# Odd output stage: the layer norm computed with channels on partitions instead of tokens on partitions

### Which function is being tuned?

```python
def _layernorm(x, g, b):
    xf = x.astype(jnp.float32)
    mu = jnp.mean(xf, axis=-1, keepdims=True)
    var = jnp.mean(jnp.square(xf - mu), axis=-1, keepdims=True)
    y = (xf - mu) * lax.rsqrt(var + EPS)
    return (y * g.astype(jnp.float32) + b.astype(jnp.float32)).astype(x.dtype)
...
    u = jax.nn.silu(_layernorm(u, ln_g, ln_b))
    return (u * jax.nn.silu(g)) @ w_out
...
    x = x + gate[:, None, :] * _rmsnorm(y, post_g[layer])
```

### Which lines change?

From tile 2 on, the tile stays with channels on partitions. VectorE adds up its 8 blocks (`sum_v`), TensorE multiplies the 128x128 result by a matrix of ones, so that each of the 128 partitions holds the sums over all channels of the 128 tokens, and VectorE subtracts the mean (`deviate`). ScalarE squares the deviations, VectorE adds up the blocks again (`sum_q`), a second product with ones gives the variances (`spread`), and VectorE scales them (`variance`). GpSimd raises the 128x128 array to the power -1/2, and VectorE multiplies the deviations by it (`norm`). SiLU reads SBUF. The 16 turns per tile are gone for tiles 2 to 15; the deviations, their squares and the small arrays have one buffer each. Within GpSimd's turn the order is now multiply, the output's norm and residual of the tile before, then the power; the loops are written out in full. The load instructions and the store wait for other events in the same sense, and are left out here.

```diff
-def odd_out(nc, st, w_hi, w_lo, o, ps_a):
+def odd_out(nc, st, w_hi, w_lo, o, ps_a, ps_b, free_at):
...
+        ps_mean, ps_var = ps_b[:, 0:P], ps_b[:, BANK:BANK + P]
+        ps_n = o.ps_n
+        dev = nt[:].rearrange("p (k t) -> p k t", t=P)
+        sq_t = nc.alloc_sbuf_tensor_at("sq_o", [P, KD, P], F32, offset=free_at)
+        junk = nc.alloc_sbuf_tensor_at("y_squares", [P, D], F32, offset=free_at + 16 * D)
+        v_sum, q_sum, var, r = [nc.alloc_sbuf_tensor_at(n, [P, P], F32, offset=free_at + 8 * D + 4 * P * i)
+                                for i, n in enumerate(("v_sum", "q_sum", "var_o", "r_o"))]
...
+        ones = st.const[:, C_ONE:C_ONE + P]
...
+        def over_keys(a):
+
+            return a[:].unsqueeze(1).broadcast_to([P, KD, P])
...
         def _(act):
             def activate(t):
-                act.wait_ge(n_turned, t + 1)
+                if t < FIRST:
+                    act.wait_ge(o.n_turned, t + 1)
+                else:
+                    act.wait_ge(n_ready, nth(t))
...
                 for k in range(KD):
-                    ins = act.activation(act_t[:, k, :], ps_n[:, k * P:(k + 1) * P], ACT.Silu,
+                    src = ps_n[:, k * P:(k + 1) * P] if t < FIRST else dev[:, k, :]
+                    ins = act.activation(act_t[:, k, :], src, ACT.Silu,
                                          scale=st.cols[:, K_LNG + k:K_LNG + k + 1], bias=st.cols[:, K_LNB + k:K_LNB + k + 1])
                 ins.then_inc(act_done, 1)
...
+            def squares(t):
+                act.wait_ge(dev_done, nth(t))
+                if t > FIRST:
+                    act.wait_ge(qsum_done, nth(t - 1))
+                act.activation(sq_t[:], dev, ACT.Square).then_inc(dev_squared, 1)
...
+            for t in range(NT):
+                if t + 1 < NT:
+                    activate(t + 1)
+                if t > 0:
+                    norm_y(t - 1)
+                if t + 2 < NT:
+                    squares(t + 2)
+                if t + 1 < NT:
+                    split(t + 1)
+            norm_y(NT - 1)
...
             def deviation(t):
-                hold(pool, st, mv_done, t + 1)
-                pool.tensor_scalar(rv[:, 0:1], mv[:, 1:2], EPS, None, ALU.add).then_inc(var_done, 1)
-                hold(pool, st, var_done, t + 1)
-                pool.tensor_tensor(rv[:, 1:2], rv[:, 0:1], st.neg_half[:, 0:1], ALU.pow).then_inc(rv_done, 1)
...
-            def tile(t, s, pair, ahead):
-                if ahead >= 2:
+                pool.wait_ge(var_ready, nth(t))
+                if t > FIRST:
+                    pool.wait_ge(n_ready, nth(t - 1))
+                pool.tensor_tensor(r[:], var[:], st.neg_half[:, 0:1].broadcast_to([P, P]), ALU.pow).then_inc(r_done, 1)
+
+            for t in range(NT):
+                if t + 1 < NT:
+                    multiply(t + 1)
+                if t > 0:
+                    rstd_y(t - 1)
+                    result(t - 1)
+                if t + 2 < NT:
                     deviation(t + 2)
...
-            over_tiles(pool, tile)
+            rstd_y(NT - 1)
+            result(NT - 1)
...
+            def sum_v(t):
+                dve.wait_ge(v_in[t % 2], 16 * (t // 2) + 16)
+                if t > FIRST:
+                    dve.wait_ge(mean_done, nth(t - 1))
+                dve.tensor_reduce(v_sum[:], vt[t % 2][:].rearrange("p k t -> p t k"), AX.X, ALU.add).then_inc(vsum_done, 1)
+
+            def deviate(t):
+                dve.wait_ge(mean_done, nth(t))
+                if t == FIRST:
+                    dve.wait_ge(o.n_turned, FIRST)
+                else:
+                    dve.wait_ge(act_done, t)
+                dve.scalar_tensor_tensor(dev, over_keys(ps_mean), -1.0 / D, vt[t % 2][:], ALU.mult, ALU.add).then_inc(dev_done, 1)
+
+            def sum_q(t):
+                dve.wait_ge(dev_squared, nth(t))
+                if t > FIRST:
+                    dve.wait_ge(var_done, nth(t - 1))
+                dve.tensor_reduce(q_sum[:], sq_t[:].rearrange("p k t -> p t k"), AX.X, ALU.add).then_inc(qsum_done, 1)
+
+            def variance(t):
+                dve.wait_ge(var_done, nth(t))
+                if t > FIRST:
+                    dve.wait_ge(r_done, nth(t - 1))
+                dve.tensor_scalar(var[:], ps_var, 1.0 / D, EPS, ALU.mult, ALU.add).then_inc(var_ready, 1)
+
             def norm(t):
-                hold(dve, st, v_turned, t + 1)
-                for n in range(2):
-                    ins = dve.bn_stats(stats[:, n, :], ps_v[:, n * BANK:(n + 1) * BANK])
-                ins.then_inc(stats_done, 1)
-                hold(dve, st, stats_done, t + 1)
-                dve.bn_aggr(mv[:], stats[:].rearrange("p a b -> p (a b)")).then_inc(mv_done, 1)
-                hold(dve, st, rv_done, t + 1)
-                hold(dve, st, n_turned, t)
-                dve.tensor_scalar(nt[:], ps_v, mv[:, 0:1], rv[:, 1:2], ALU.subtract, ALU.mult).then_inc(n_done, 1)
-
-            def split(t, s):
-                hold(dve, st, mhi_done, t + 1)
-                dve.tensor_tensor(m_lo[s][:], m_t[:], m_hi[s][:].bitcast(F32), ALU.subtract).then_inc(mlo_done, 1)
-
-            def tile(t, s, pair, ahead):
-                if ahead >= 2:
-                    norm(t + 2)
-                if ahead >= 1:
-                    split(t + 1, 1 - s)
-                hold(dve, st, ry_done, t + 1)
-                hold(dve, st, res_done, t)
-                dve.scalar_tensor_tensor(yn[:], ps_y[s], ry[:], st.gate[1][:], ALU.mult, ALU.mult).then_inc(yn_done, 1)
-
-            over_tiles(dve, tile)
+                dve.wait_ge(r_done, nth(t))
+                dve.wait_ge(dev_squared, nth(t))
+                dve.tensor_tensor(dev, dev, over_keys(r), ALU.mult).then_inc(n_ready, 1)
+
+            def split(t):
+                dve.wait_ge(mhi_done, t + 1)
+                dve.tensor_tensor(m_lo[t % 2][:], m_t[:], m_hi[t % 2][:].bitcast(F32), ALU.subtract).then_inc(mlo_done, 1)
+
+            def scale_y(t):
+                dve.wait_ge(ry_done, t + 1)
+                dve.wait_ge(res_done, t)
+                dve.scalar_tensor_tensor(yn[:], ps_y[t % 2], ry[:], st.gate[1][:], ALU.mult, ALU.mult).then_inc(yn_done, 1)
+
+            sum_v(FIRST)
+            for t in range(NT):
+                if FIRST <= t + 1 < NT:
+                    norm(t + 1)
+                if t + 3 < NT:
+                    sum_v(t + 3)
+                if t + 2 < NT:
+                    deviate(t + 2)
+                    sum_q(t + 2)
+                if t > 0:
+                    scale_y(t - 1)
+                if t + 1 < NT:
+                    split(t + 1)
+                if t + 2 < NT:
+                    variance(t + 2)
+            scale_y(NT - 1)
...
-            def turn_v(t, s, pair):
-                pe.wait_ge(v_in[s], 16 * pair + 16)
-                pe.wait_ge(n_done, t)
-                for k in range(KD):
-                    mm = pe.transpose(ps_v[:, k * P:(k + 1) * P], vt[s][:, k, :], ident)
-                mm.then_inc(v_turned, 1)
+            def mean(t):
+                pe.wait_ge(vsum_done, nth(t))
+                if t > FIRST:
+                    pe.wait_ge(dev_done, nth(t - 1))
+                pe.matmul(ps_mean, ones, v_sum[:], start=True, stop=True).then_inc(mean_done, 1)
+
+            def spread(t):
+                pe.wait_ge(qsum_done, nth(t))
+                if t > FIRST:
+                    pe.wait_ge(var_ready, nth(t - 1))
+                pe.matmul(ps_var, ones, q_sum[:], start=True, stop=True).then_inc(var_done, 1)
...
+            for t in range(NT):
+                if 0 < t < NT - 2:
+                    mean(t + 2)
                 pe.wait_ge(mlo_done, t + 1)
...
+                        if 0 < t < NT - 2 and n == 1 and k == KD // 2:
+                            spread(t + 2)
...
+                    if t == 0 and n == 0:
+                        turn_n(1)
+                        mean(FIRST)
                 mm.then_inc(y_done, 1)
...
+                if t == 0:
+                    spread(FIRST)
...
-        odd_out(nc, st, w_hi, w_lo, o, ps_a)
+        odd_out(nc, st, w_hi, w_lo, o, ps_a, ps_b, base + 4 * D)
```

More of the change, by code:

```diff
@@ L2740, in odd_out @@
         vt, gt, xt, nt, act_t, m_t, m_hi, m_lo, yn, res = o.vt, o.gt, o.xt, o.nt, o.act_t, o.m_t, o.m_hi, o.m_lo, o.yn, o.res
-        stats, mv, rv, ssy, msy, ry = o.stats, o.mv, o.rv, o.ssy, o.msy, o.ry
+        ssy, msy, ry = o.ssy, o.msy, o.ry
         v_in, g_in, x_in = o.v_in, o.g_in, o.x_in
-        v_turned, stats_done, mv_done, var_done, rv_done = o.v_turned, o.stats_done, o.mv_done, o.var_done, o.rv_done
-        n_done, n_turned, act_done, m_done, mhi_done, mlo_done = o.n_done, o.n_turned, o.act_done, o.m_done, o.mhi_done, o.mlo_done
+        act_done, m_done, mhi_done, mlo_done = o.act_done, o.m_done, o.mhi_done, o.mlo_done
         ps_y = [ps_a[:, 0:D], ps_a[:, D:2 * D]]
-        ps_v, ps_n = o.ps_v, o.ps_n
+        ps_mean, ps_var = ps_b[:, 0:P], ps_b[:, BANK:BANK + P]
```

(159 more changed lines are left out.)

### What does the profiler show before the change?

How to read it: one execution, slowest core, us unless ns; L and a number is a source line. 1 busy time by engine, 2 the same in 40 slices (tenths; PEclk the granted TensorE clock), 3 DMA queues, 4 the chain that set the end, 5 groups by cost and what they waited for, 6 DMA issues and landing times. The chain is left out here.

```text
span 2310.6 us, 31013 instructions
## 1 busy us (share of the span) xinstructions
PE 2242.0 (97%) x11298; PEld 1884.8 (82%) x11298; DVE 1370.0 (59%) x2083; ACT 1125.9 (49%) x2095; POOL 900.6 (39%) x665
## 2 busy tenths in 40 slices
PE   5999999999999999999999989998999999999998
PEld 5888888898897788888888878887888888888886
DVE  7333336343435776767677642115999999994442
ACT  5555534222224555555555535556555566663432
POOL 6322222232222111101101023232999999992454
PEclk9999999999999999999999999999999999999999
DMA  7533323534444222222131323331111211145553
GB/s 304 183 136 136 136 78 132 173 120 151 137 149 141 56 65 69 65 69 65 32 83 33 105 105 112 134 118 37 46 55 42 69 55 42 64 167 163 157 172 101
DMA packets 151298, 245.75 MB, mean 106 GB/s; under 512 B 8964, under 2 KB 95236, under 8 KB 146566
## 3 DMA queue, kind: packets, MB, share of 16 engines
q1 hardware_dynamic: 146566, 235.73, 31.0%
q10 hardware_dynamic: 4608, 8.39, 1.0%
HBM read 157.84 MB, written 86.25 MB: 106 GB/s over the span
## 5 line engine op out<-in xcount | busy, mean ns | idle before, releaser
L2410 POOL TENSOR_TENSOR conv_g<-conv_g,product 128x1024 f32<-128x1024 f32 x160 | 385.0, 2408 | 34.2 <-ACT product L2459 24.5
L2554 DVE SCALAR_TENSOR_TENSOR ps_b<-u,cols,ps_b 128x1024 f32<-128x1024 f32 x304 | 391.7, 1288 | 9.2
L2670 PE MATMUL ps_a<-ho_hi,wp_lo 128*128 128x512 f32 x768 | 300.2, 391 | 6.8 <-DVE h_left L2610 6.8
L2671 PE MATMUL ps_a<-h_left,wp_hi 128*128 128x512 f32 x768 | 299.6, 390 | 0.0
L2672 PE MATMUL ps_a<-ho_hi,wp_hi 128*128 128x512 f32 x768 | 299.5, 390 | 0.0
L2459 ACT ACTIVATE product<-u,cols 128x1024 f32<-128x1024 f32 x160 | 183.3, 1151 | 170.3 <-POOL conv_g L2410 169.0
L1771 DVE TENSOR_TENSOR pt_lo<-ps_pt,pt_hi 128x512 fp32r<-128x512 f32 x256 | 176.1, 688 | 136.0 <-ACT pt_hi L1666 134.0
L1666 ACT ACTIVATE pt_hi<-ps_pt 128x512 fp32r<-128x512 f32 x256 | 154.4, 604 | 202.9 <-PE ps_pt L1858 202.1
L1761 DVE TENSOR_REDUCE mx<-ps_s 128x1 f32<-128x512 f32 x248 | 168.2, 683 | 34.3 <-PE ps_s L1850 32.6
L1659 ACT ACTIVATE probs<-ps_s,bias 128x512 f32<-128x512 f32 x248 | 168.8, 700 | 17.6 <-DVE bias L1767 9.3
L2670 PEld LDWEIGHTS ps_a<-ho_hi,wp_lo 128*128 128x128 f32 x768 | 144.6, 188 | 38.6 <-DVE h_left L2610 8.7
(11 more groups left out here) (445 smaller groups left out, 5435.4 us busy)
## 6 DMA issues: line engine op xcount, KB each, us to landing
scratch_ret_pack<-pack SPq DMA_DIRECT2D x14, 1280.0 KB, 5.5
pack<-scratch_ret_pack SPq DMA_DIRECT2D x14, 1280.0 KB, 6.4
ada<-in_ada_w_dram SPq DMA_DIRECT2D x16, 768.0 KB, 6.1
wp_raw<-in_od_w_in_dram SPq DMA_DIRECT2D x24, 512.0 KB, 3.9
xt<-in_x_dram SPq DMA_DIRECT2D x16, 512.0 KB, 6.2
ada<-in_ada_w_dram SPq DMA_DIRECT2D x8, 1024.0 KB, 9.3
mix_e<-scratch_mix SPq DMA_DIRECT2D x16, 512.0 KB, 4.5
x_e<-in_x_dram SPq DMA_DIRECT2D x16, 512.0 KB, 5.0
```

Of the source, the lines that this page charges most:

```text
L2410: pool.tensor_tensor(half(conv_g, h), half(conv_g, h), product[adds(c, i, h) % 2][:], ALU.add).then_inc(added, 1)
L2554: dve.scalar_tensor_tensor(acc[h], units(c, k, h), params(c, k), acc[h], ALU.mult, ALU.add).then_inc(tap, 1)
L2670: pe.matmul(dst, lo[:, k, :], h_hi[:, k, t], start=k == 0, stop=False)
L2671: pe.matmul(dst, hi[:, k, :], h_lo[:, k, t], start=False, stop=False)
```

### What were the times without the change?

| | before |
|---|---|
| median of 3 runs (lowest, highest) | 2313.79 us (2311.18, 2315.13) |
| profiled execution, its own time | 2312.47 us |
| span of the profile | 2310.6 us |
| TensorE busy, share of the span | 2242.0 us, 97% |
| VectorE, ScalarE, GpSimd busy | 1370.0, 1125.9, 900.6 us |
| back turns of the stage, L2902: 120, mean 272 ns | 15.5 us busy, a group of 8 lasts 1.04 us |
| turns of the stage, L2895: 112, mean 273 ns | 14.5 us busy, a group of 8 lasts 1.04 us |
| square of the projected tile, ScalarE, L2827, 128x1024 | mean 1025 ns |
| split, high part, ScalarE, L2819, 128x1024 | mean 1061 ns |
| split, low part, VectorE, L2876, 128x1024 | mean 1226 ns |

### Faster or slower?

The edit cost 13.0% of the run time.

| | before | after |
|---|---|---|
| median (lowest, highest) | 2312.48 us (2310.65, 2315.13), 4 runs | 2610.92 us (2609.18, 2611.34), 4 runs |
| ratio to before, 95% interval | | 1.1299 [1.1285, 1.1312] |
| span of the profile | 2310.6 us | 2609.6 us |
| TensorE busy, share of the span | 97% | 87% |
| GpSimd busy | 900.6 us | 1191.7 us |

The kernel became 13.0% slower, 298 us. GpSimd's busy time grew by 291 us, and one group of instructions is the reason. These are the instructions that name the tile neg_half in the kernel after (count, minimum/median/maximum ns, first and last start); they answer to the earlier trace rows.

What follows compares the result with a forecast made beforehand. GpSimd's wide power and the waits around it were to bound: first power ends at 2135, thirteen periods of 33.4 us reach 2569, 31 us more: span 2600, time 2603 us, 12.5% slower. The range (limits not given) covers 2 us of period.

Steps and rivals of the forecast that it cites:

- The power's cost: GpSimd's power on 128 columns: 0.4 us plus 0.158 us a column, 20.6 us each, 14 times.
- The power on the path: On GpSimd, the next power starts about 12.8 us after the last ended, so the period is 33.4 us, not 12.5.
- One term of those 12.8 us: GpSimd's residual add, between one power's end and the next one's start, taken at 2.39 us.
- the handovers: Passing work from one engine to another between two powers: 0.15 to 0.35 us each.
- TensorE beside it: TensorE's products in this stage, even at half speed, fit beside GpSimd's period of 33.4 us.
- the ring: Power, norm, SiLU, multiply, small norm, scaling and residual add before the next power: 33.4 us a tile.
- The gain that would come back: In this stage, were TensorE still the bound, removing about 2 us of turns from 14 tiles saves some 25 us.
- the other side: GpSimd's wide power costs hardly more than one column; TensorE binds at about 10.7 us a tile, 2289 us; no chance given.
- TensorE's own term: On TensorE, about 2 us of turns leave each of 14 tiles and two small products enter; about 10.7 us a tile.

### Why was the prediction right, and where it was off?

The main cause: the change widened GpSimd's power of -1/2 from one column to 128, and that instruction costs by the column. It took 20.75 us on 128 columns against 0.55 us on one, 14 times, and from the norm on all work of a tile waits for it. With a multiplication in place of the power, and nothing else altered, the changed kernel took 2323.34 us instead of 2610.92, ratio 1.0059 [1.0042, 1.0076] to the kernel before; so the power makes some 284 of the 298 us, each taken against the kernel before of its own series.

- **The power's cost.** It was extrapolated from one, two and four columns (554, 715, 1030 ns) as 0.4 us plus 0.158 us a column, 20.6 us in all. It took 20.75 us. With the power on 64 columns and a multiplication on the other 64, the power took 10.54 us and the kernel 2473.01 us: 64 and 128 columns lie on the same line.
- **The power on the path.** The step was that GpSimd cannot begin the next power until norm, SiLU, multiply, small norm, the scaling behind VectorE's queue and the residual add are through. This held: VectorE waited 316.8 us for the power in 14 waits. The period was put at 33.4 us and measured at 34.09, with 13.3 us beside the power instead of 12.8. Thirteen periods make 9.0 us of error; the first power began at 2111.8 us instead of 2114, which took 2.2 us of it back by chance.
- **One term of those 12.8 us was too small.** The residual add was taken at its old 2.39 us and took 3.28. The scaling was put at about 8.7 us after the power's end and began 8.74 us after it (2311.73 - 2302.99). Part of the excess was given back by the handovers, put at 0.15 to 0.35 us each: the residual add began 0.08 us after the scaling's end (2313.00 to 2313.08), and the next power right at the add's end.
- **TensorE beside it.** It was forecast that the products, even at half speed, fit beside the ring. They did: one tile's ran from 2312.3 to 2326.3 us, 14 of the 34 us, and in the steady part the chain of waits has no products in it. At the end they count: the span was to end 31 us after the last power and ended 33.9 us after it (2609.6 - 2575.7). The last tile's products took 13.4 us (2586.0 to 2599.4) instead of 10.4. In the kernel before 48 products took 11.0 us at the full clock, so the term was 0.6 us short; the other 2.4 us came with the lower clock at which they began (granted 0.50 from 2585 to 2588 us).
- **The gain that would come back was misjudged.** The step that failed was the other side: that with a cheap power TensorE would bind again at 10.7 us a tile, for 2289 us, and that the turns taken away would then be worth some 25 us. With a multiplication of 0.40 us in the power's place the period was 13.79 us and the kernel still 0.6% slower than before. The turns had been TensorE's own cost, in a stage that TensorE bound; the ring that replaced them is longer than the 12.5 us of before by itself, and the prediction's own sum said so: 12.8 us beside the power and 0.4 us for a cheap one are 13.2 us. That its single buffers close this ring is read from the kernel's waits; no run gave it a second buffer. TensorE's own term was mis-sized too. The turns were taken at 2 us a tile, but neighbouring instructions overlap: in the kernel before they kept the products back for 1.67 us (2201.71 to 2203.38), and the 48 products took the 11.0 us up to 2214.39, more than the 10.7 us in which they were to fit.

TensorE in the kernel before, from one tile's turns to the next (start us, us, instruction):

```profile
2201.71 1.04 PE L2902 MATMUL ps_b<-const,nt 128*128 128x128 f32 x8
2202.59 1.04 PE L2895 MATMUL ps_b<-const,vt 128*128 128x128 f32 x8
2203.38 0.47 PE L2924 MATMUL ps_a<-w_last_hi,mo_lo 128*128 128x512 f32 x1
...
2214.39 1.03 PE L2902 MATMUL ps_b<-const,nt 128*128 128x128 f32 x8
```

Put alone into the kernel before, as an instruction whose result nobody reads, the wide power cost 264 us (2572.47 us, one run, against 2308.57). That is near the 284 us that its removal gave back: there the period rose by 19.1 us (31.59 - 12.5) for a power of 20.74 us.

### What carries over to other kernels?

When a layout turns a one-column quantity into a full-width array, look up the slope of each small operation in rows of two widths before trusting its one-column time: a power that was 4% of a tile became more than a tile. Then sum the ring of dependences through the single buffers, without the suspect, against the old period: an engine that sets the pace and is relieved gives back only what the next ring leaves, and here that ring was longer already.

### What did the hardware show that was not expected?

**A residual add slowed by VectorE's split.** The last three residual adds of the kernel after, and the split that ran beside the first (start us, us, instruction):

```profile
2584.74 1.21 DVE L2928 TENSOR_TENSOR mo_lo<-m_t,mo_hi 128x1024 fp32r<-128x1024 f32 x1
2584.90 3.28 POOL L2874 TENSOR_TENSOR res<-yn_o,x_o 128x1024 f32<-128x1024 f32 x1 [1.40 <-DVE yn_o L2933]
...
2590.48 2.40 POOL L2874 TENSOR_TENSOR res<-yn_o,x_o 128x1024 f32<-128x1024 f32 x1 [1.40 <-DVE yn_o L2933]
...
2602.96 2.34 POOL L2874 TENSOR_TENSOR res<-yn_o,x_o 128x1024 f32<-128x1024 f32 x1 [1.40 <-DVE yn_o L2933]
```

Beside VectorE's split, which reads two arrays from SBUF, GpSimd's add takes 3.28 us; with VectorE idle it takes 2.34 to 2.40 us. The split itself keeps its 1.21 us, as it was 1.226 us before. The Trainium skill, GPSIMD Engine Reference, section 1 (Specifications), says that GpSimd shares its SBUF interfaces with VectorE and contends with VectorE instructions that have two SBUF inputs; by that rule the trace agrees, and the add pays some 0.9 us. In the kernel before, the same add took 2.39 to 2.40 us beside VectorE's batch-norm statistics, which read PSUM, and in the kernel after the multiply took 2.35 us beside the deviation, which has one input in SBUF. So a busy VectorE is not enough to slow GpSimd. No run took the split away to test it.

**A sum across blocks is slower than a pass.** VectorE's two sums read 1024 elements of each partition in steps of 128 elements, and took 1.88 and 1.90 us in the median (up to 1.99), against 1.22 us for the norm over as many. Not every reduction is slower than a pass: VectorE's maximum over 512 neighbouring elements, in an earlier stage, takes 0.68 us, and a subtraction over 512 there 0.69, both from PSUM. The Trainium skill, Vector Engine (DVE) Microarchitecture Reference, section 5.2 (Measured stream behaviour on trn2), has a source that hops at every element at 1.73 ns a column, where contiguous ones take 1.05; an estimate from that page is 1024 x 1.73 ns = 1.77 us plus its 75 ns per instruction, 1.85 us. The trace's medians agree within 3%, though its hop is 512 bytes and the page's 4 KiB. No run changed the order of reading.

**TensorE's clock between tiles.** Busy us of each engine and PEclk, the granted clock, in stretches of one period of the kernel after:

```profile
core 0: us, PE busy (x) PEld busy (x) DVE busy (x) ACT busy (x) POOL busy (x), PEclk, DMA share, GB/s
2322.00:2327.00 5.00, 4.25 (x19) 3.19 (x17) 0.00 (x0) 0.00 (x0) 5.00 (x1) 1.00 0.03 9
...
2332.00:2338.00 6.00, 0.00 (x0) 0.00 (x0) 0.89 (x1) 0.00 (x0) 5.07 (x1) 0.50 0.00 0
2338.00:2345.00 7.00, 0.00 (x0) 0.00 (x0) 4.35 (x4) 6.22 (x12) 3.10 (x3) 0.50 0.10 27
2345.00:2351.00 6.00, 5.04 (x13) 4.08 (x14) 3.43 (x4) 0.08 (x1) 3.83 (x2) 0.50 0.18 56
```

After the products end at 2326 us, TensorE idles until 2346, and the clock is granted at 0.50, the 1.2 GHz level; the next products begin at that level before it rises again. It cost nothing in the steady part, where the chain of waits has no piece of TensorE, and some 2.4 us at the last tile, as worked out above.
